# Trunk layer on eight cores: common first transfers ahead of the branch, `w_in` by columns, paced later weights, and ten gate/up pairs as steps of the mixing order

### What does this kernel compute?

```python
mod = (silu(c) @ w_ada + b_ada)[:, None, :]
shift1, scale1, gate1, shift2, scale2, gate2 = jnp.split(mod, 6, axis=-1)
h = rms_norm(x, norm1_w) * (1 + scale1) + shift1
proj = h @ w_in                     # 1024 -> 2832 columns: q, k, v, z, a, b, attention q, k, v
gq, gk, gv = split(silu(causal_depthwise_conv(proj[q, k, v], conv_w)))
o_g = gated_delta_rule_chunked(l2_norm(gq), l2_norm(gk), gv, g, beta)   # chunks of 64, state in order
o_g = rms_norm(o_g, gdn_norm_w) * silu(gz)
o_s = sliding_window_attention(rms_norm(sq), rms_norm(sk), sv, sinks)   # window 128
x = x + gate1 * (concat(o_g, o_s) @ w_out)
h2 = rms_norm(x, norm2_w) * (1 + scale2) + shift2
x = x + gate2 * ((silu(h2 @ w_gate) * (h2 @ w_up)) @ w_down)            # 2816 wide: 22 blocks of 128
```

### What was edited?

Five things are changed. The first transfers that both programs share (constants, two tiles of x, four pieces of `w_ada`, the k and v columns of `w_in`) are issued before the branch. `w_in` is loaded in column groups with one semaphore each, one transfer per group, and a projection step waits only for its own group; HEAD loads q, z/a/b and attention after that, TAIL a/b. The later `w_ada` pieces, and TAIL's remaining `w_in` columns, go in pieces of which at most two are in flight. Ten of the 22 gate/up pairs of the first FFN group become steps "fp" of the mixing list, placed among the last "wo" and "bT" steps, with `actT` split into blocks at other addresses; the buffers `sg` and `gate_row` move too. All places are new.

```diff
+EARLY_PAIRS = 10
...
+COLUMNS = {"q": (0, 512), "k": (512, 1024), "v": (1024, 1536), "z_ab": (1536, 2080), "ab": (2048, 2080), "attention": (2080, 2832)}
...
-    ('E',): (0.2944, 0.4352, 0.4896, 0.1317), ('KK',): (0.4768, 0.5266, 0.5049, 0.2006), ('QK',): (0.7131, 0.8260, 0.7244, 0.8891),
...
+    ('E',): (-0.0378, -0.5647, -0.6976, -0.0686), ('KK',): (0.0790, 0.0094, -0.2619, 0.2408), ('QK',): (0.3486, 0.5567, -0.6642, 0.0719),
...
+    "bT": (18.0399, 18.2980, 18.3342, 18.5134, 18.7550, 19.0004, 19.3292, 19.4840, 19.6827, 20.0286, 20.2915, 21.0063, 21.1603, 22.9820, 25.1185, 29.9032, 31.3126, 36.9113, 50.7039),
+    "fp": (22.1720, 26.1259, 27.0764, 29.5296, 29.8103, 30.4517, 35.1860, 35.8768, 36.4100, 41.6755),
...
+    "bT": (30.3514, 30.9983, 31.5858, 32.1367, 32.5031, 33.1886, 33.4171, 33.4796, 35.9858, 38.7007, 40.4404, 45.3389, 56.3363),
+    "fp": (33.3174, 36.1365, 36.7832, 37.7562, 39.7267, 41.5967, 43.4506, 44.7715, 48.8202, 54.0772),
...
-HEAD = Part(0, HEAD_TILES, PLACE_HEAD, OUT_HEAD, {4: -0.0079, 5: 0.5352, 6: 0.9361, 7: 2.0609, 8: 2.4249, 9: 2.8476, 10: 3.7663, 11: 4.5727}, 8, 8)
-TAIL = Part(HEAD_TILES, SEQ_TILES - HEAD_TILES, PLACE_TAIL, OUT_TAIL, {4: 1.7695, 5: 2.4354, 6: 3.3228, 7: 4.2324, 8: 4.2585, 9: 6.1412, 10: 6.1615, 11: 6.8918}, 9, 24)
+HEAD = Part(0, HEAD_TILES, PLACE_HEAD, OUT_HEAD, {4: -0.6876, 5: 0.8073, 6: 1.0903, 7: 2.5232, 8: 3.1688, 9: 3.8605, 10: 4.0496, 11: 5.1642}, 8)
+TAIL = Part(HEAD_TILES, SEQ_TILES - HEAD_TILES, PLACE_TAIL, OUT_TAIL, {4: -0.8914, 5: 2.5807, 6: 2.9095, 7: 3.9562, 8: 5.2839, 9: 5.8665, 10: 6.9234, 11: 7.5169}, 11)
...
+    if st == "fp":
+        return [("fg", "d"), ("fu", "d")]
...
+            take(ring, (name, 0, s[1]) if s[0] == "fp" else (name,) + tuple(s[1:]))
...
+        for fc in range(0 if tg else EARLY_PAIRS, NFC):
...
-        actT3 = area(early0, 5632).bitcast(BF16).rearrange("p (k t) -> p k t", k=NFC)
-        sg = [area(early0 + 5632 + 512 * i, 512) for i in range(2)]
-        assert early0 + 6656 <= early1
+        actT = [area(early0 + (4096 + 256 * fc if fc < EARLY_PAIRS else 256 * (fc - EARLY_PAIRS)), 256).bitcast(BF16) for fc in range(NFC)]
+        assert early0 + 4096 + 256 * EARLY_PAIRS <= early1 and 256 * (NFC - EARLY_PAIRS) <= 3072
+        gate_row = area(early0 + 3072, 1024)
+        sg = [area(sqb0 + 512 * i, 512) for i in range(2)]
...
+        def sync_start(e, o):
+            e.dma_start(out=consts[:], in_=const_d).then_inc(l_const, 16)
+            for t in range(2):
+                e.dma_start(out=xt[t][:], in_=x_d[t * 128:(t + 1) * 128, :]).then_inc(l_x[t], 16)
+            for i in range(2):
+                e.dma_start(out=ba[i][:, :], in_=bgate_d[:, i * 512:(i + 1) * 512]).then_inc(l_ba[i], 16)
...
+        def load_columns(e, name):
+            a, b = COLUMNS[name]
+            e.dma_start(out=win3[:, :, a:b], in_=win_v[:, :, a:b]).then_inc(l_win[name], 16)
+
+        def pool_start(e, o):
+            e.dma_start(out=cb[:], in_=cb_d).then_inc(l_cb, 16)
+            for ci in range(4):
+                if wa_before[ci] is not None:
+                    b, j = o.plan[("ada", wa_before[ci])]
+                    e.wait_ge(full_[b], j + 1)
+                e.dma_start(out=wa[wa_of[ci]][:, :], in_=wada_d[ci]).then_inc(l_wa[wa_of[ci]], 16)
+            load_columns(e, "k")
+            load_columns(e, "v")
+
         def pool_program(e, o):
             part, steps, plan, rank, latest, last_nT = o.part, o.steps, o.plan, o.rank, o.latest, o.last_nT
             def load_wa(ci):
                 if wa_before[ci] is not None:
                     b, j = plan[("ada", wa_before[ci])]
                     e.wait_ge(full_[b], j + 1)
-                e.dma_start(out=wa[wa_of[ci]][:, :], in_=wada_d[ci]).then_inc(l_wa[wa_of[ci]], 16)
-
-            e.dma_start(out=cb[:], in_=cb_d).then_inc(l_cb, 16)
-            for ci in range(4):
-                load_wa(ci)
+                for kc in range(8):
+                    hs = slice(kc * 512, (kc + 1) * 512)
+                    load_piece(wa[wa_of[ci]][:, hs], wada_d[ci][:, hs])
+
+            pieces = [0]
+
+            def load_piece(out, in_):
+                q = pieces[0]
+                if q >= 2:
+                    e.wait_ge(l_piece[q % 2], 16 * (q // 2))
+                e.dma_start(out=out, in_=in_).then_inc(l_piece[q % 2], 16)
+                pieces[0] += 1
+
             def after_tile(t):
                 if t >= 0:
                     e.wait_ge(s_xh, rank[("nx", t)] + 1)
 
             if part.ns == 0:
-                for kc in range(8):
-                    e.dma_start(out=win3[:, kc, 0:1536], in_=win_v[:, kc, 0:1536]).then_inc(l_wkv, 16)
+                load_columns(e, "q")
+                load_columns(e, "z_ab")
                 e.dma_start(out=abias[:], in_=abias_d).then_inc(l_abias, 16)
-                for kc in range(8):
-                    e.dma_start(out=win3[:, kc, 1536:2832], in_=win_v[:, kc, 1536:2832]).then_inc(l_wrest, 16)
+                load_columns(e, "attention")
                 for ci in range(4, 12):
                     after_tile(2 + ci // 2)
                     load_wa(ci)
             else:
-                for kc in range(8):
-                    e.dma_start(out=win3[:, kc, 512:1536], in_=win_v[:, kc, 512:1536]).then_inc(l_wkv, 16)
-                e.dma_start(out=win3[:, :, 2048:2080], in_=win_v[:, :, 2048:2080]).then_inc(l_wkv, 16)
+                load_columns(e, "ab")
                 for ci in range(4, 12):
                     after_tile(ci)
                     load_wa(ci)
                     if ci == 4:
                         e.dma_start(out=abias[:], in_=abias_d).then_inc(l_abias, 16)
                     kc = ci - 4
-                    e.dma_start(out=win3[:, kc, 0:512], in_=win_v[:, kc, 0:512]).then_inc(l_wrest, 16)
-                    e.dma_start(out=win3[:, kc, 1536:2048], in_=win_v[:, kc, 1536:2048]).then_inc(l_wrest, 16)
-                    e.dma_start(out=win3[:, kc, 2080:2832], in_=win_v[:, kc, 2080:2832]).then_inc(l_wrest, 16)
+                    load_piece(win3[:, kc, 0:512], win_v[:, kc, 0:512])
+                    load_piece(win3[:, kc, 1536:2048], win_v[:, kc, 1536:2048])
+                    load_piece(win3[:, kc, 2080:2832], win_v[:, kc, 2080:2832])
...
+            def pieces_landed(count):
+                e.wait_ge(l_piece[0], 16 * ((count + 1) // 2))
+                e.wait_ge(l_piece[1], 16 * (count // 2))
+
+            columns_waited = set()
+
+            def columns_landed(*names):
+                for name in names:
+                    if name in columns_waited:
+                        continue
+                    columns_waited.add(name)
+                    if part.ns and name not in ("k", "v", "ab"):
+                        pieces_landed(part.pieces_per_chunk * 8)
+                    else:
+                        e.wait_ge(l_win[name], 16)
+
             def ada(ci):
                 pt, _, filled = fill(("ada", ci))
-                e.wait_ge(l_wa[wa_of[ci]], 16 * (wa_turn[ci] + 1))
+                if ci < 4:
+                    e.wait_ge(l_wa[wa_of[ci]], 16 * (wa_turn[ci] + 1))
+                else:
+                    pieces_landed(part.pieces_per_chunk * (ci - 4) + 8)
...
+            def ffn_pair(tg, fc):
+                size, t0 = part.sizes[tg], part.firsts[tg]
+                if fc == 0:
+                    for t in range(t0, t0 + size):
+                        bank_read(("bTa", t))
+                        bank_read(("bTv", t))
+                for i, nm in enumerate(("fg", "fu")):
+                    pt, _, filled = fill((nm, tg, fc))
+                    k = 2 * fc + i
+                    if tg == 0:
+                        e.wait_ge(l_blk[k % 8], 16 * (k // 8 + 1))
+                    for kc in range(8):
+                        ins = mm(v3(pt[:, 0:size * 128], size), blocks[k][:, kc, :], oT4[:, t0:t0 + size, kc, :], kc == 0, kc == 7)
+                    ins.then_inc(filled, 1)
+
...
-                    if not kv_waited:
-                        e.wait_ge(l_wkv, 16 * part.wkv_loads)
-                        kv_waited = True
-                    if (st == "z" or (part.ns and n >= part.fp)) and not rest_waited:
-                        e.wait_ge(l_wrest, 16 * part.wrest_loads)
-                        rest_waited = True
+                    columns_landed("z_ab" if st == "z" else "qkv"[s[2] // 4])
...
+                    columns_landed("ab" if part.ns else "z_ab")
...
+                    columns_landed("z_ab", "attention")
...
+                    ffn_pair(0, n)
...
+            for tg in range(len(part.sizes)):
+                size = part.sizes[tg]
+                for fc in range(0 if tg else EARLY_PAIRS, NFC):
+                    ffn_pair(tg, fc)
...
+            def ffn_gate(tg, fc):
+                pg, _, freed = have(("fg", tg, fc))
+                k = tg * NFC + fc
+                if k == 0:
+                    b, j = plan[("ab", part.np - 1)]
```

(114 more changed lines are left out.)

### What does the profiler show before the change?

How to read it: one execution, slowest core, us unless ns; L and a number is a source line. 1 busy time by engine, 2 the same in 40 slices (tenths; PEclk the granted TensorE clock), 3 DMA queues, 4 the chain that set the end, 5 groups by cost and what they waited for, 6 DMA issues and landing times.

```text
span 1313.8 us, 45136 instructions; the slowest of 8 cores (1302.6 to 1313.8 us)
## 1 busy us (share of the span) xinstructions
PE 1172.9 (89%) x17683; PEld 775.0 (59%) x17683; DVE 697.6 (53%) x1544; ACT 595.0 (45%) x1450; POOL 80.4 (6%) x125
## 2 busy tenths in 40 slices
PE   0478888888889999999999998788799999999998
PEld 0166665566666777777777776554344455565553
DVE  4224566567666576677767777778311222222222
ACT  1175555545556878778777773236311011010110
POOL 0101010111200000000000002000520000000000
PEclk9788899889898999999999997779899999999999
DMA  6916472641221001001010007725990200200101
GB/s 115 175 36 142 96 142 48 134 134 57 82 52 35 19 19 35 19 19 35 4 35 3 3 3 199 174 86 189 214 203 1 97 33 1 96 1 32 65 1 64
DMA packets 33507, 95.32 MB, mean 73 GB/s; under 512 B 4624, under 2 KB 7824, under 8 KB 31632
## 3 DMA queue, kind: packets, MB, share of 16 engines
q0 software_dynamic: 17168, 36.37, 16.0%
q1 hardware_dynamic: 16128, 55.96, 12.7%
HBM read 111.90 MB, written 16.78 MB: 98 GB/s over the span
## 4 chain that ended last, share of the span: by engine, by line
PE 83%; issue 6%; DVE 4%; DMA 3%; ACT 2%; POOL 0%; DVEq 0%; POOLq 0%; ACTq 0%
PE ps L998 19%; PE ps L770 14%; PE ps L1008 9%; PE ps L779 6%; PE ps L854 4%; PE ps L968 3%; PE ps L868 3%; PE ps L870 3%; PE ps L823 3%; DMA arena<-w_in 2%; PE ps L928 2%; PE ps L724 1%; DMA arena<-w_ada 1%; PE ps L709 1%; PE ps L907 1%
## 5 line engine op out<-in xcount | busy, mean ns | idle before, releaser
L998 PE MATMUL ps<-arena 128*128 128x384 bf16 (+1 forms) x1408 | 249.8, 341 | 0.7 <-issue 0.7
L770 PE MATMUL ps<-arena 128*128 128x256 bf16 x1472 | 200.7, 286 | 8.0 <-DMA arena<-w_in 4.5
L998 PEld LDWEIGHTS ps<-arena 128*128 128x128 bf16 x1408 | 138.1, 98 | 111.9 <-issue 3.0
L1175 ACT ACTIVATE arena<-ps 128x384 f32<-128x384 f32 (+1 forms) x88 | 45.5, 518 | 293.2 <-PE ps L998 293.2
L770 PEld LDWEIGHTS ps<-arena 128*128 128x128 bf16 x1472 | 139.4, 102 | 34.1 <-issue 9.1
L1470 DVE TENSOR_TENSOR arena<-arena,ps 128x384 bf16<-128x384 f32 (+1 forms) x88 | 51.7, 588 | 195.3 <-PE ps L998 190.3
L1008 PE MATMUL ps<-arena 128*128 128x512 bf16 x572 | 124.1, 379 | 0.0
L1357 DVE TENSOR_TENSOR arena<-arena,ps 128x512 bf16<-128x512 bf16 x128 | 87.6, 684 | 67.8 <-PE ps L870 64.1
L1059 ACT ACTIVATE arena<-ps,arena 128x128 bf16<-128x128 bf16 x256 | 92.7, 469 | 45.5 <-PE ps L756 45.0
L1348 DVE TENSOR_TENSOR arena<-ps,arena 128x256 bf16<-128x256 f32 x160 | 67.5, 422 | 77.9 <-PE ps L854 76.3
L870 PE MATMUL ps<-arena 64*64 64x32 bf16 x2560 | 100.8, 183 | 4.6 <-issue 4.2
(11 more groups left out here) (180 smaller groups left out, 1753.3 us busy)
## 6 DMA issues: line engine op xcount, KB each, us to landing
arena<-x SPq DMA_DIRECT2D x45, 512.0 KB, 4.1
arena<-w_ada POOLq DMA_DIRECT2D x12, 1024.0 KB, 10.3
x_rows<-arena SPq DMA_DIRECT2D x13, 512.0 KB, 2.9
arena<-x_rows SPq DMA_DIRECT2D x13, 512.0 KB, 3.2
y<-arena SPq DMA_DIRECT2D x13, 512.0 KB, 2.6
arena<-w_gate POOLq DMA_DIRECT2D x22, 256.0 KB, 9.5
arena<-w_up POOLq DMA_DIRECT2D x22, 256.0 KB, 9.5
arena<-w_down POOLq DMA_DIRECT2D x22, 256.0 KB, 18.8
```

Source lines behind the costliest of these rows:

```text
L770: ins = mm(pt[:, 0:w], win3[:, kc, c0:c0 + 128], hT3[n % 2][:, kc, 0:w], kc == 0, kc == 7)
L998: ins = e.matmul(v3(pt[:, 0:size * 128], size), lhsT=blocks[k][:, kc, :], rhs=oT4[:, t0:t0 + size, kc, :], start=kc == 0, stop=kc == 7)
```

### How long did it take before?

| what | value |
|---|---|
| device time, median of 3 | 1317.19 us (1315.15 to 1317.31) |
| the profiled execution's own time | 1315.37 us |
| its span, slowest core (core 5, TAIL) | 1313.8 us |
| spans of the HEAD cores 0, 2, 4, 6 | 1302.6, 1306.3, 1307.2, 1310.1 us |
| spans of the TAIL cores 1, 3, 5, 7 | 1311.5, 1309.4, 1313.8, 1306.0 us |
| PE / PEld / DVE / ACT busy, core 5 | 1172.9 / 775.0 / 697.6 / 595.0 us |
| chain that ended last | PE 83%, issue 6%, DVE 4%, DMA 3%, ACT 2% |

### What was expected?

TensorE was taken to set the end, running gate/up and down matmuls without a gap after the mixing part, with bandwidth the limit at the start. The sum was 1317 - 16 - 7 - 3 - 3 = 1288 us, range 1272 to 1302 us.

### Faster or slower?

Run time went down by 1.5%.

The changed kernel takes 1295.62 us (median of 4, 1292.85 to 1296.87), the kernel before 1316.17 us beside it (1314.98 to 1317.31). The ratio is 0.9845, 95% interval 0.9829 to 0.9861: 20.5 us faster. On another occasion it took 1296.38 us, ratio 0.986 (0.9836 to 0.9884). All times, ranges and ratios here are those of executions in which neither die ran slower than the other at a lower clock.

A forecast was written before the change was run, and what follows sets the result against it.

The forecast's parts named there:

- Ten pairs at the end of the mixing part, 16 us taken: End of mixing part, 820 to 937 us: ten moved gate/up pairs fill two thirds of TensorE's 24.3 us idle, gaining 16 us.
- Half the bytes ahead of the first projection, 7 us: Start, bandwidth-limited: loading 2 MB of k instead of 4.1 MB ends the first wait earlier; half of that counted, 7 us.
- 13.6 us: Start: how much earlier the first wait ends with half the bytes before the first projection; half counted, as 7 us.
- Transfers ahead of the branch, 3 us: Start: transfers issued before the branch save perhaps 3 us of the chain's 9.24 us of issue.
- New places and paced pieces, 3 us in the middle: Middle of the kernel: new places and paced pieces of weight transfers were taken to gain 3 us.
- The feared case: Pairs wait on weight blocks or hold up last tiles' norms; mixing stretches over 35 us, about 1325 us; slower 0.03.

### Why was the prediction right, and where it was wrong?

**Main cause.** The time fell from 1316.17 to 1295.62 us, and the ten gate/up pairs inside the mixing part are what the gain hangs on: with these pairs alone moved behind the last mixing step the kernel took 1317.57 us, no faster than the kernel before (ratio 1.0005, 0.998 to 1.003). Between last projection and first down matmul they save 16 us on TAIL cores (223.4 to 207.3 us) and 14 us on HEAD cores (227.3 to 213.0 us). The early start gives TAIL 9.2 us at the first projection; the new order of the other steps takes 4 us back at the end, and the middle 0.9 us. No run put the pairs into the kernel before by themselves.

**Ten pairs at the end of the mixing part, 16 us taken: right in mechanism, and in size partly by luck.** Of 24 us idle between 820 and 937 us I took two thirds as filled. The pairs did bring 16.1 us on TAIL, but only 10.7 us of them are idle time filled; the other 5.4 us are the same matmuls running faster, at a granted clock of 0.90 for 0.86 (core 3, 780 to 1000 us), which the forecast had named but not priced. Against the kernel before the end shrank by 12.1 us only, 6.8 us idle and 5.3 us busy, since the new order without the pairs made it 4 us longer. In the 117 us of the forecast the idle time fell from 24.4 to 17.6 us, 6.8 us and not 16.

**Half the bytes ahead of the first projection, 7 us: this step failed.** I read a DMA share of 0.99 and a 27.98 us transfer as a first wait set by the bytes of `w_in`. Before, two of the four TAIL cores never waited for `w_in` and two waited 4.5 and 4.8 us: most of it landed while TensorE was still at the `w_ada` steps (36.9 to 40.5 us of waits), so halving it could save 5 us at most. And TAIL never waited for k: the k columns landed at 46.3 to 48.4 us, about 9 us ahead of v (56.0 to 57.2 us), but TAIL's first projection step in the list uses v, so the half that counted was the later one. With v and a/b waited for at once it began 2.0 us later. A small slip stands in the sum as well: 13.6 us is what 2 of 4.1 MB take of 27.98 us, and what is saved is the other part, 14.3 us. On HEAD, whose first step uses k, the wait was real: with q, k and v waited for at once the first projection began 10.6 us later, but the last one 1.4 us later, and the span was the same.

**Transfers ahead of the branch, 3 us: mis-sized.** With the same transfers behind the branch TAIL's first projection began 8.5 us later and its spans were about 8 us longer (1298.0 beside 1290.4 us); HEAD's did not move by more than 1 us. The chain's 9.24 us of "issue" was TAIL's side of the branch: GpSimd's first transfer came at 11.30 us behind it and at 1.57 us ahead of it. The Trainium skill, "Runtime: NRT & Kernel Launch", section "Instruction fetch mechanics", says that a taken branch to a target outside the window of fetched pages has to fetch the target first; the two sides' 3.19 us (HEAD) and 11.30 us (TAIL) agree with that in direction.

**New places and paced pieces, 3 us in the middle: wrong.** TAIL's middle became 0.9 us longer. With early start and pacing but the old places, and the pairs behind the mixing part, the kernel took 1321.67 us, slower than before: `w_ada` steps waited 24.3 us (core 3). The new places cut that to 8.4 us, so on TAIL they mostly repair what pacing costs. On HEAD the new order is worth 9.5 us at the end (236.8 to 227.3 us, both without the pairs), a gain that the forecast did not have. Pacing is not a plain loss: with eight pieces in flight in place of two TensorE's pauses that wait for no other engine and no data rose from 5.0 to 15.8 us on TAIL and from 4.3 to 9.5 us on HEAD (68 to 420 us), and the kernel took 1303.34 us beside 1296.38 us, intervals overlapping.

**The sum.** Forecast 10 + 3 + 16 = 29 us and 1288 us. Measured on TAIL: 9.2 at the start (nearly all from the branch), -0.9 in the middle, 12.1 at the end, 20.4 us. The 8.6 us too many are 3.9 of the middle, 3.9 of the end and 0.8 of the start, whose sum came out nearly right from two terms that were both wrong. The feared case, pairs that wait for weight blocks or hold up the last tiles' norms, did not come: on the TAIL cores no pair waited for a block in 860 to 1000 us, and the last transposes came 8 to 24 us later, but between matmuls that had to run anyway.

**Open.** The pairs account for 14 to 16 of the 21 us between the kernel with them inside and the one with them behind; the rest stands ahead of the first pair, in equal steps at a slightly lower clock (0.95 for 0.96), and is near the scatter of single executions. In the kernel's time neither the start ahead of the branch nor waiting by column is told apart from nothing (0.987 each beside 0.9845). What a TAIL order that begins with the k columns would gain was not run.

### What carries over to other kernels?

Independent matmuls that are ready before the end of a dependent tail belong into its gaps: here they filled 10.7 us of idle time, and the matmuls around them took 5.4 us less at the higher granted clock. Before a transfer is made smaller, ask which wait ended last: a queue at a 0.99 share may still deliver in time. When a load is split so that its first part comes early, look at which part the first step in the list uses. When loads are paced, move the steps that use them later in the in-order queues too, or the lead won elsewhere goes into waiting for them.

### What did the runs show of the hardware?

- The two sides of one branch did not start alike: GpSimd's first transfer came at 3.19 us on HEAD cores and at 11.30 us on TAIL core 3 of the same program (11.0 to 11.9 us on the four TAIL cores), and at 1.57 us when it stood ahead of the branch.
- Most of TensorE's pauses over 1 us with no visible cause ("issue") are, by their timing, waits for instructions: 39 of 43 on the TAIL cores of the kernel before (68 to 420 us) ended 2.1 to 2.8 us after a packet of the DMA queue of kind "instruction" began. All "issue" pauses, short ones too, came to 26.7 us a core before, 15.8 us with eight weight pieces in flight, 5.0 us with two. The Trainium skill, "Runtime: NRT & Kernel Launch", section "Instruction fetch mechanics", says that the sequencer fetches instructions through a DMA queue of its own and that this is mostly hidden; the queue is there in this trace, and most fetches were hidden: 53 packets a core came with some 11 pauses over 1 us. That data transfers delay them no run shows: half of the 26.7 us fell behind the last weight transfer.
- Two 2 MB transfers issued 0.9 us apart on GpSimd's queue landed one behind the other: the k columns after 22.7 us, at 46.9 us, and the v columns after 31.1 us, at 56.2 us (TAIL core 3).
